# Forgetting attention: cumulative sums and causal mask added to the scores by VectorE from a broadcast table, in place of small matrix products

**Trace summary.** One profiled execution on the slowest core, in us unless ns is written; L12 is line 12 of the kernel. 1 busy time (PEld: TensorE's weight loads), 2 busy tenths in 40 slices (PEclk: granted clock), 3 DMA queues, 4 the chain that ended last, 5 costly groups with the idle time before them and its releaser, 6 DMA issues.

```text
span 2912.8 us, 33063 instructions
## 1 busy us (share of the span) xinstructions
PE 2891.3 (99%) x13566; PEld 2414.7 (83%) x13566; DVE 1956.5 (67%) x2560; ACT 1361.8 (47%) x1746; POOL 61.7 (2%) x108
## 2 busy tenths in 40 slices
PE   8999999999999999999999999999999999999999
PEld 8998788888887888888888888888888888888887
DVE  5666675668876674477787766555897667447664
ACT  5545544444554443444446565444454444344443
POOL 1000000000011000000001000000000000000000
PEclk9999999999999999999999999999999999999999
DMA  7455555555566555555556555555555555555554
GB/s 267 157 188 182 180 184 173 203 200 194 202 240 229 196 194 190 199 189 188 193 197 201 178 171 191 171 179 181 202 189 201 188 198 192 191 199 188 191 199 159
DMA packets 84103, 561.76 MB, mean 193 GB/s; under 512 B 10067, under 2 KB 10211, under 8 KB 19056
## 3 DMA queue, kind: packets, MB, share of 16 engines
q1 hardware_dynamic: 77760, 544.80, 54.7%
q0 software_dynamic: 3456, 10.01, 1.1%
q10 hardware_dynamic: 2736, 4.83, 0.7%
HBM read 557.50 MB, written 3.68 MB: 193 GB/s over the span
## 4 chain that ended last, share of the span: by engine, by line
PE 97%; DVE 2%; DMA 1%; ACT 1%; issue 0%; POOL 0%; DVEq 0%; ACTq 0%
PE acc L618 94%; PE misc L618 2%; DVE w_lo L1387 1%; PE misc L622 0%; DMA raw<-in_w_in 0%; DMA xT<-in_xT 0%; DVE heads_turned L1488 0%; ACT w_hi L971 0%; DMA lam_vec<-in_lam_vectors 0%; ACT junk L958 0%; DVE lru_work L1644 0%; ACT u_hi L953 0%; ACT prob L950 0%; DVE prob L1393 0%; DVE u_lo L1393 0%
## 5 line engine op out<-in xcount | busy, mean ns | idle before, releaser
L1387 DVE TENSOR_TENSOR w_lo<-raw,w_hi 128x1024 fp32r<-128x1024 f32 x1032 | 1256.2, 1220 | 776.0 <-ACT w_hi L971 771.0
L971 ACT ACTIVATE w_hi<-raw 128x1024 fp32r<-128x1024 f32 x1032 | 1087.4, 1056 | 1264.9 <-PE acc L618 1263.3
L618 PE MATMUL acc<-w_hi,v_hi 128*128 128x512 f32 x1408 | 548.1, 389 | 0.0
L618 PE MATMUL acc<-w_hi,v_lo 128*128 128x512 f32 x1408 | 547.8, 389 | 0.0
L618 PE MATMUL acc<-w_lo,v_hi 128*128 128x512 f32 x1408 | 547.7, 389 | 0.0
L618 PE MATMUL acc<-w_hi,u_hi 128*128 128x512 f32 (+1 forms) x1248 | 493.3, 395 | 0.0
L618 PE MATMUL acc<-w_hi,u_lo 128*128 128x512 f32 (+1 forms) x1248 | 483.2, 387 | 0.0
L618 PE MATMUL acc<-w_lo,u_hi 128*128 128x512 f32 (+1 forms) x1248 | 482.7, 387 | 0.0
L618 PEld LDWEIGHTS acc<-w_hi,v_hi 128*128 128x128 f32 x1408 | 264.3, 188 | 57.3 <-issue 2.6
L618 PEld LDWEIGHTS acc<-w_lo,v_hi 128*128 128x128 f32 x1408 | 264.3, 188 | 55.0
L618 PEld LDWEIGHTS acc<-w_hi,v_lo 128*128 128x128 f32 x1408 | 264.3, 188 | 54.8
(11 more groups left out here) (307 smaller groups left out, 2985.9 us busy)
## 6 DMA issues: line engine op xcount, KB each, us to landing
raw<-in_w_gates SPq DMA_DIRECT2D x112, 1024.0 KB, 4.8
raw<-in_w_ffn_gate SPq DMA_DIRECT2D x88, 1024.0 KB, 4.8
raw<-in_w_ffn_up SPq DMA_DIRECT2D x88, 1024.0 KB, 4.8
raw<-in_w_ffn_down SPq DMA_DIRECT2D x88, 1024.0 KB, 4.8
raw<-in_w_in SPq DMA_DIRECT2D x67, 1024.0 KB, 4.8
raw<-in_w_out SPq DMA_DIRECT2D x32, 1024.0 KB, 4.9
raw<-in_w_branch SPq DMA_DIRECT2D x24, 1024.0 KB, 4.8
raw<-in_w_mem SPq DMA_DIRECT2D x8, 1024.0 KB, 4.9
```

The source lines that it names most:

```text
L618: return e.matmul(o, w, x, start=start, stop=stop, skip_group_check=True)
L971: e.activation(m.w_hi[:, n % PART_SLOTS, 0:HALF_KT * cols], m.raw[:, c % RAW_SLOTS, o * cols:(o + HALF_KT) * cols], ACT.Copy).then_inc(s[" ...
L1387: return e.tensor_tensor(o, a, b, op)
```

**Old kernel.**

| what | value |
|---|---|
| time, median of 3 runs | 2915.22 us (2914.96 to 2916.41) |
| the profiled execution's own time | 2914.66 us |
| its span in the trace | 2912.8 us |
| TensorE (PE) busy | 2891.3 us, 99% |
| VectorE (DVE) busy | 1956.5 us, 67% |
| ScalarE (ACT) busy | 1361.8 us, 47% |
| GpSimd (POOL) busy | 61.7 us, 2% |
| chain that ended last | PE 97%, DVE 2%, DMA 1%, ACT 1% |
| PE waiting for DVE `w_lo`, whole span | 13.8 us in 2 waits, the longest 13.1 us |
| all PE waits in 370 to 520 us (forgetting attention) | none |
| granted PE clock in 370 to 520 us | 1.00 |
| DMA share in 370 to 410 us | 0.60 |
| streamed 128x512 products, one start to the next (402.95 and 403.18 us) | 0.23 us |

**Task.**

```python
def forgetting_attention(q, k, v, logf):          # logf = log_sigmoid(cf + fox_b_f)
    cum = jnp.cumsum(logf, axis=1).transpose(0, 2, 1)
    ...
        logits = jnp.einsum('bqhd,bshd->bhqs', qblk, k).astype(jnp.float32) * scale
        logits = logits + cq[..., None] - cum[:, :, None, :]
        logits = jnp.where(causal, logits, NEG_INF)
        p = jax.nn.softmax(logits, axis=-1)
        return jnp.einsum('bhqs,bshd->bqhd', p.astype(v.dtype), v)
```

**Change tried.** VectorE makes the cumulative sums as before. GpSimd then stores the four rows to DRAM and reads them back broadcast to all 128 partitions, in one transfer of 512 KB. From it VectorE makes one table for all heads and both query tiles: minus the sums, with the mask added on the diagonal blocks. The query's own sum is dropped. TensorE computes the scores alone; VectorE adds the table to them on their way out of PSUM, and the maximum and the exponents read that result from SBUF. The pause between the sums and the first scores grows by two halves. A constant, `fox_select`, and its load go away.

```diff
@@ GpSimd
+    e.wait_ge(s["fox_dve"], FOX_DVE("sums"))
+    e.dma_start(dram["scratch_sums"], m.cfT[0:4, :]).then_inc(s["sums_stored"], 16)
+    e.wait_ge(s["sums_stored"], 16)
+    e.dma_start(m.sums_all[:, :, :].rearrange("p a b -> p (a b)"),
+                dram["scratch_sums"].rearrange("a b -> (a b)").unsqueeze(0).partition_broadcast(P)).then_inc(
+        s["sums_landed"], 16)
@@ TensorE
-        yield 3 + 4 + 1 + 1 + 2
+        yield 3 + 4 + 1 + 5
...
-            need(("fox_dve", FOX_DVE("terms")))
-
-            def extra(o, qt, h=h):
-                n = P * (qt + 1)
-                matmul(o, m.q_sums[0:36, h, qt * P:(qt + 1) * P], m.k_sums[0:36, h, 0:n], False, False)
-                return matmul(o[:, n - P:n], m.ident[:, :], m.diag_mask[:, :], False, True)
-
-            banded_scores(bank, m.cqT[:, h, :], m.ckT[:, h, :], "fox_pe", extra)
-            bank_free[i] = ("fox_act", FOX_ACT("exp", h))
+            banded_scores(bank, m.cqT[:, h, :], m.ckT[:, h, :], "fox_pe")
+            bank_free[i] = ("fox_dve", FOX_DVE("logits", h))
@@ ScalarE
-            exponents(m.prob[h % 2], bank, m.attn[h % 2], "fox_act")
+            exponents(m.prob[h % 2], m.prob[h % 2], m.attn[h % 2], "fox_act")
@@ VectorE
         e.tensor_tensor_scan(m.cfT[rows, :], m.ones[rows, :], f, 0.0, ALU.mult, ALU.add).then_inc(done, 1)
-        yield
-        e.wait_ge(done, at("sums"))
-        for h in range(4):
-            ts(m.q_sums[rows, h, :], m.cfT[rows, :], m.fox_select[rows, h:h + 1], ALU.mult,
-               m.fox_select[rows, 8:9], ALU.add)
-            i = ts(m.k_sums[rows, h, :], m.cfT[rows, :], m.fox_select[rows, 4 + h:5 + h], ALU.mult,
-                   m.fox_select[rows, 9:10], ALU.add)
-            if h == 3:
-                i.then_inc(done, 1)
-            if h % 2:
-                yield
+        yield 4
+        by_tile = m.sums_all[:, :, :].rearrange("p h (t k) -> p h t k", t=2)
+        mask = m.diag_mask[:, :].unsqueeze(1).to_broadcast([P, 4, P])
+        e.wait_ge(s["sums_landed"], 16)
+        ts(m.fox_bias_rows[:, :, 1, :], by_tile[:, :, 0, :], -1.0, ALU.mult).then_inc(done, 1)
+        for t in range(2):
+            i = tt(m.fox_bias_rows[:, :, 2 * t, :], mask, by_tile[:, :, t, :], ALU.subtract)
+        i.then_inc(done, 1)
+        yield
         for h in range(4):
             total = m.attn[h % 2][:, 2:4]
             bank = task_bank()
+            if h == 0:
+                e.wait_ge(done, at("masked"))
             e.wait_ge(s["fox_pe"], FOX_PE("scores", h))
-            row_max(m.attn[h % 2], bank, done)
+            tt(m.prob[h % 2][:, :], bank[:, 0:384], m.fox_bias_rows[:, h, :, :].rearrange("p a b -> p (a b)"),
+               ALU.add).then_inc(done, 1)
+            e.wait_ge(done, at("logits", h))
+            row_max(m.attn[h % 2], m.prob[h % 2], done)
```

More of the change, by code:

```diff
@@ L182 @@
 FOX_PE = Steps("scores", "turn", "av", head=("turn_cf",))
-FOX_DVE = Steps("max", "inv", "copy", "y_lo", head=("f", "neg", "e", *LOG1P, "floor", "log", "sums", "terms"))
+FOX_DVE = Steps("logits", "max", "inv", "copy", "y_lo", head=("f", "neg", "e", *LOG1P, "floor", "log", "sums", "past", "masked"))
 FOX_ACT = Steps("exp", "p", "y_hi", head=("e",))
@@ L337, in __init__ @@
         self.subln_col, self.head_gain_cols = self.small("subln_col", [1]), self.small("head_gain_cols", [4])
-        self.fox_bias, self.fox_select = self.small("fox_bias", [1]), self.small("fox_select", [10])
+        self.fox_bias = self.small("fox_bias", [1])
         self.sink_rows, self.table = self.small("sink_rows", [8]), self.small("table", [6])
@@ L365, in __init__ @@
         self.lam_vec = spot("lam_vec", r, 36.75, [4, 64])
-        self.q_sums, self.k_sums = spot("q_sums", r, 0, [4, SEQ]), spot("k_sums", r, 4, [4, SEQ])
+        self.fox_log, self.fox_work = spot("fox_log", r, 0, [2, SEQ]), spot("fox_work", r, 4, [4, SEQ])
+        self.sums_all, self.fox_bias_rows = spot("sums_all", r, 0, [4, SEQ]), spot("fox_bias_rows", r, 4, [4, 3, P])
         self.diag_r, self.r_rows = spot("diag_r", q, 0, [2, P]), spot("r_rows", q, 1, [SEQ])
@@ L450 @@
     "lru_dve", "lru_pe", "lru_act", "lam_landed", "diff_pe", "diff_dve", "diff_act", "diff_squares", "diff_root",
-    "win_pe", "win_dve", "win_act", "fox_pe", "fox_dve", "fox_act",
+    "win_pe", "win_dve", "win_act", "fox_pe", "fox_dve", "fox_act", "sums_stored", "sums_landed",
     "bias_landed0", "bias_landed1", "gate_tanh", "mixed_added", "ffn_tanh", "ffn_scales", "v_squares", "u2_squares", "v2_squares",
@@ L529, in pool_program @@
                      ("head_gain_cols", m.head_gain_cols[:, :]), ("fox_bias", m.fox_bias[0:36, :]),
-                     ("c_fox_select", m.fox_select[0:36, :]), ("table", m.table[0:32, :]),
+                     ("table", m.table[0:32, :]),
                      ("lru_gate_w", m.gate_w[:, :, :])):
@@ L686, in lru @@
             i, bank = task_bank()
-            need(("consts_landed", 16 * 11))
+            need(("consts_landed", 16 * 10))
             need(("lru_dve", LRU_DVE("conv33")))
@@ L705, in paired_scores, with banded_scores @@
         mm.then_inc(s[done], 1)
-    def banded_scores(o, q, k, done, extra=None):
+    def banded_scores(o, q, k, done):
         for qt, (a, b) in enumerate(SPANS):
-            mm = matmul(o[:, a:b], q[:, qt * P:(qt + 1) * P], k[:, 0:b - a], qt == 0, extra is None)
-            if extra:
-                mm = extra(o[:, a:b], qt)
+            mm = matmul(o[:, a:b], q[:, qt * P:(qt + 1) * P], k[:, 0:b - a], qt == 0)
         mm.then_inc(s[done], 1)
@@ L1203, in fox @@
         e.wait_ge(s["fox_dve"], FOX_DVE("e"))
-        activate(m.k_sums[0:36, 1, :], m.k_sums[0:36, 1, :], ACT.Exp).then_inc(s["fox_act"], 1)
-        yield 1 + 4 + 1 + 1 + 2
+        activate(m.fox_work[0:36, 1, :], m.fox_work[0:36, 1, :], ACT.Exp).then_inc(s["fox_act"], 1)
+        yield 1 + 4 + 1 + 5
         for h in range(4):
-            bank = task_bank()
+            task_bank()
             yield
             e.wait_ge(s["fox_dve"], FOX_DVE("max", h))
-            exponents(m.prob[h % 2], bank, m.attn[h % 2], "fox_act")
+            exponents(m.prob[h % 2], m.prob[h % 2], m.attn[h % 2], "fox_act")
             yield 2
@@ L1297, in heads @@
             e.wait_ge(s["q_gain_done"], 1)
-            e.wait_ge(s["consts_landed"], 16 * 11)
+            e.wait_ge(s["consts_landed"], 16 * 10)
         e.wait_ge(s[f"acc_freed{b.slot}"], b.after)
@@ L1771, in fox @@
         rows = slice(0, 36)
-        f, exp_f, v, v2 = (m.k_sums[rows, i, :] for i in range(4))
-        log, neg = m.q_sums[rows, 0, :], m.q_sums[rows, 1, :]
+        f, exp_f, v, v2 = (m.fox_work[rows, i, :] for i in range(4))
+        log, neg = m.fox_log[rows, 0, :], m.fox_log[rows, 1, :]
         bank = task_bank()
@@ L2081, in constants @@
     rope = np.stack([np.cos(ang), np.sin(ang)]).astype(np.float32).reshape(2, 2, P, 64).transpose(2, 0, 1, 3)
-    fox_select = np.zeros((36, 10), np.float32)
-    fox_select[:4, :4], fox_select[32:, 4:8] = np.eye(4), -np.eye(4)
-    fox_select[32:, 8] = fox_select[:4, 9] = 1.0
     return {
@@ L2089, in constants @@
         "c_dist_d": np.concatenate([diag, band, diag], 1).astype(np.float32),
-        "c_fox_select": fox_select,
         "c_onehots": onehots,
@@ L2163 @@
     dram["scratch_rows"] = nc.dram_tensor("scratch_rows", (6, BW), F32, kind="Internal").ap()
+    dram["scratch_sums"] = nc.dram_tensor("scratch_sums", (4, SEQ), F32, kind="Internal").ap()
     out = nc.dram_tensor("out_tokens", (2, P, D), F32, kind="ExternalOutput").ap()
```

**Outcome.** Change in run time: -0.29%.

| what | before | after |
|---|---|---|
| time, median of 7 runs | 2915.4 us (2914.96 to 2916.41) | 2907.2 us (2905.91 to 2907.89) |
| the profiled execution's own time | 2914.66 us | 2907.2 us |
| its span | 2912.8 us | 2905.3 us |
| PE busy | 2891.3 us | 2883.4 us |
| DVE busy | 1956.5 us | 1957.5 us |

The ratio of the times is 0.9971, with a 95% interval from 0.9961 to 0.9981. The medians differ by 8.2 us. The two traced executions differ by 7.5 us, in span and in own time alike; the traced execution of before was one of 0.7 us under its median, so this 0.7 us lies in which run was traced, and no step of a trace shows it.

A forecast was written before the change was run, and what follows sets the result against it. The prediction took TensorE to bound the kernel where the change acts; removed products of four heads give 6.4 us, nothing is added to TensorE: 2915.2 - 6.4 = 2908.8 us, range 2907.0 to 2911.5.

The forecast's parts named there:

- TensorE bounds this stage: Between 370 and 520 us TensorE waits for nothing, its granted clock is full, and the chain of waits is 97% TensorE.
- what it loses comes off the end one for one: What the change takes out of TensorE's queue comes off the end, as long as nothing new makes it wait.
- the one term: The removed sums' and mask products on TensorE: 0.74 + 0.87 = 1.61 us in one head, 6.4 us for four heads.
- The round trip through DRAM: Sums' store and broadcast, landing at 413 to 416 us; VectorE waits up to 3 us, covered by 8 us of prepared halves.
- VectorE's load: VectorE loses eight small operations, gains three for the table and one addition per head: perhaps one or two microseconds more.

**Why the time came out 1.6 us lower than the forecast sum.**

The change took 16 small products off TensorE, which never waits in this stage, and that is the whole of the gain: with those products left out and everything else as before, the kernel took 2907.4 us, against 2915.1 us before and 2907.2 us with the full change. In TensorE's timeline the stretch from a head's first score product to the second product of the weight stream behind it fell from 2.77 to 0.89 us, four times 1.9 us, 7.6 us in the trace.

Point by point:

- That TensorE bounds this stage and that what it loses comes off the end one for one held: 7.59 us are gained between 371 and 907 us, and the same 7.43 us lead is there at 900 and at 1961 us.
- The step that failed is the size of the one term. The forecast took, in one head, the gaps from the start of each sums' product to the start of the product behind the mask's, 0.74 + 0.87 = 1.61 us, as the whole price of the removed products, and four of these, 6.4 us, led to 2908.8 us. The price was 1.88 us per head, 7.6 us in the trace. The medians differ by 8.2 us: 2907.2 us lies at the low end of the forecast range of 2907.0 to 2911.5 us, and by the ratio of the runs, 0.9971 of 2915.4 us, the time is 2906.9 us, just below it. Of the 1.6 us, 1.2 us are this term; the other 0.4 us is less than the spread of either kernel's runs (1.5 and 2.0 us).
- What that step missed: part of the price of the removed products lay in gaps that it left with the products that stay. In the trace before, the two score products and the first stream product behind them took 0.31 + 0.53 + 0.32 = 1.16 us of the stretch from one start to the next; after the change the same three took 0.89 us. Two thirds of the 0.27 us lay right ahead of the sums' products: with only the sums' products left out, the gaps behind the two score products were 0.22 and 0.44 us, 0.09 us shorter each. The other 0.09 us lay at the seam with the stream, where the first stream product's record begins before the last mask product is through.
- The 0.09 us ahead of each sums' product belong to a wait at each change in the rows of the stationary operand, the one that is loaded ahead of a product (36 rows in the sums' products, 128 in their neighbours). These waits make up about two fifths of what the removed products cost. With the product of 36 rows replaced by one of 128 rows, same number, columns and order, the stretch fell by 0.79 us, 0.20 us for each of four changes, and the time by 3.2 us. With the same products only put in another order, so that the rows change twice and not four times per head, the stretch fell by 0.39 us. The rest of a head's 1.89 us goes with the columns: 0.65 us for the sums (1.98 to 1.33 us when they were left out, 768 columns over all passes) and 0.45 us for the mask (1.33 to 0.88 us, 512 columns), 0.85 and 0.88 ns a column.
- The loads' records show the wait but not its inner reason. In these heads a load of 128 rows behind a product of 128 rows starts ahead of its own product, mostly by 0.1 to 0.2 us; a load behind a product with another number of rows starts together with its own. The Trainium skill, "TensorE: Matmul & The Clock Gate", section "The mechanism", says that a load is pulled ahead of running products if its row group doesn't conflict with theirs or if it goes to the background weight buffer. The trace shows loads of 128 rows pulled ahead under products of the same 128 rows (430.29 us for a product at 430.51 us); whether that buffer allows it no run shows. The same section says that loads overlap running products only where the row groups differ. The measurement stands against that: loads of the same 128 rows overlapped, and those of another number of rows did not.
- The round trip through DRAM was harmless, as forecast, and its time came out near the estimate partly by luck: it was expected to land at 413 to 416 us and landed at about 412.8 us, with a store that took 3.2 us in place of 1.6 us and a broadcast that took no longer for twice the bytes. VectorE, expected at its wait near 413 us, was there at 410.85 us and waited 1.98 us, and TensorE not at all.
- VectorE's load was forecast to grow by one or two microseconds; its busy time rose from 1956.5 to 1957.5 us. The longer pause, the table and the reads from SBUF cost nothing that can be measured: the kernel without the products and without any of these took 2907.4 us against 2907.2 us.

**What to carry to other kernels.**

On an engine that never waits, a few small products among large ones are worth removing even if another engine must do a little more, as long as that engine's new waits (1.98 us here) don't reach the first. Their price is read over a stretch from the first product that the change touches to one of the stream that begins undisturbed, since gaps between starts hide a part in the neighbours that stay. Where small products have to stay, keep the rows of the stationary operand the same as the neighbours', or group those with other rows: with a product of 36 rows a head's stretch was 2.77 us, with one of all 128 in its place 1.98 us.

**What the runs showed of the hardware.**

- A change between 128 and 36 rows of the stationary operand cost TensorE about 0.20 us, in both directions together 0.39 to 0.40 us a pair, at a granted clock of 1.00. The streamed operand changes its rows with it, and no run parts the two.
- The pattern is not peculiar to 36 rows. In the kernel before, the load of the window attention's score products, 64 rows, starts at 350.44 us with its product (350.45 us), after 0.36 us without a load. Nor is it a matter of rows alone: a load of 128 rows and 64 columns starts at 371.31 us, together with its product, after 0.35 us, while one of 128 rows and 36 columns runs ahead (375.05 us for 375.28 us). What these changes cost was not measured.
- The load of 36 rows took as long as that of 128 (182 to 186 ns in the records of the sums' products, 188 ns for the stream), so its fewer rows save nothing. The Trainium skill, "TensorE: Matmul & The Clock Gate", section "LDWEIGHTS (loading the stationary operand)", says the same of loads of 32 and 128 rows, and the trace agrees.
- A broadcast of 512 KB landed after 5.7 us, no later than those of 256 KB in the kernel before (median 5.8 us). The store of four rows ahead of it, 4 KB, took 3.2 us; three stores of two longer rows, 4 KB each, took 1.6 to 4.4 us in the kernel before, so the number of rows is not shown to be the reason.
